# Weights stationary and tokens moving in the queries and in FFN2's gate and up products of a hybrid decoder step

## The chip, the cores and the metric

The kernel runs on all 8 cores of one Trainium2 chip as one program. The metric is the device time in microseconds of the slowest core, the median of several executions.

## The reference

One decoder layer over a prompt of 512 tokens and 8 sample tokens, model width 1024, in float32:

```python
h = h + 0.5 * rms(SwiGLU_1(rms(h)))                     # FFN1, 1024 -> 2816 -> 1024
qA kA vA qB kB vB gA gB = split(rms(h) @ w_in)          # 12 heads of A in 3 groups, 8 heads of B, width 64
oA = merged dilated-window attention of the 3 groups    # over the prompt, or over the sample's cache
oB = stick-breaking attention                           # paged cache for the sample
h = h + rms((sigmoid(gA) * (oA @ p_a) + sigmoid(gB) * (oB @ p_b)) @ w_o)
h = h + 0.5 * rms((silu(u @ w2_gate) * (u @ w2_up)) @ w2_down),  u = rms(h)   # FFN2
```

It returns h for both token groups and the new rows of the key and value caches.

## The kernel before

**Tokens.** Each core owns M = 66 tokens: 64 of the prompt and 2 sample tokens. FFN1 and the keys and values are computed by every core for all N = 512 token columns. Queries, attention outputs, the merge and FFN2 are computed for the 66 own tokens alone. In the arrays of 512 columns the own ones lie four columns apart (OWN_COLS, step RES = 4).

**Precision.** Every f32 operand is split into a high part in f32r (a copy by ScalarE) and a low part (the difference, by VectorE or, in FFN1, by GpSimd). A product is three matmuls: high by high, high by low, low by high (`product`, L1451 to L1453).

**Weights.** They come as a stream of chunks of 1 MB (STREAM), loaded by SP into raw buffers, with up to ten places; a place is loaded again when the low part of the chunk in it has been made. High and low parts have HL = 3 places: ScalarE (`tops`) makes the high part of chunk i in two halves once TensorE is through with chunk i-3, and VectorE (`low`, L978) makes the low part behind it. All engines follow STREAM in an order written out by hand, with semaphores between them.

**Queries.** qb0, qb1 (heads of B) and qa0 to qa2 (of A) are chunks of 8 slices of 128 rows by 256 columns. The 66 tokens are stationary, the 256 weight columns move: rows of tokens come out. ScalarE scales them into q_tok, TensorE transposes them (`turn_queries`, two transposes of 66x128 a chunk), VectorE copies them to q_b or q_a. qb reads its tokens from u_hi and u_lo with step 4; qa reads ux_hi and ux_lo, which GpSimd has copied together.

**FFN2.** It has UPS = 6 blocks of 512 hidden columns (the last has 256). A block has two chunks of gate weights (G), two of up weights (V), each 4 slices of 128 rows by 512 columns, and the two down chunks (D) of the block before. The last block has one narrow G and V, G10 and V10, of 8 slices by 256 columns. Tokens are stationary (`up_rows`); ScalarE takes silu of the gate rows, VectorE multiplies by the up rows into hid_tok, TensorE transposes hid_tok (`turn_hidden`, four transposes a block), ScalarE and VectorE split the result into hid_hi2 and hid_lo2, and the down chunks use those as the stationary operand (`down_rows`, `last_pair`). The factor 1/rms is one number per token row, stat[:, 28].

**Banks.** Every result has a place in one of 8 PSUM banks in a fixed order (`_results`); `wait_full` waits for a result and `wait_read` for its being read. `keep_clock` issues f32 matmuls of ones of 128 columns, START_FILL = 24 at the start and MERGE_FILL = 9 ahead of FFN2; f32 matmuls have two records each in the trace, one per pass.

## Time and profile before

| | |
|---|---|
| median of 3 runs | 657.53 us (656.06 to 733.01) |
| profiled execution, its time | 656.01 us |
| its span, slowest core (core 2) | 654.2 us (all cores 651.0 to 654.2) |
| TensorE busy | 638.7 us, 98% |
| weight loads (PEld) busy | 514.7 us, 79% |
| VectorE, ScalarE, GpSimd busy | 414.7, 284.9, 180.5 us |
| queries of B, of A | 420.4 to 426.4, 476.9 to 485.5 us |
| FFN2's products | 552.6 to 648.5 us |

The profile follows one execution on the slowest core. PE is the matmul side of TensorE and PEld its weight loads, which overlap matmuls. The printed duration of a matmul holds its latency, and matmuls overlap each other, so the time that one takes from its engine is the distance between two starts. A form "128*66 128x512" is a stationary operand of 128 rows and 66 columns and a moving one of 512 columns. PEclk is the share of TensorE's full clock that was granted.

### The profile page before, as it was taken

The page shows a single profiled execution, that of the slowest core. Times are in us where ns is not written, and L with a number is a line of the kernel's source. Part 1 is how long each engine was busy: PE and PEld are TensorE (multiplying, and loading weights), DVE is VectorE, ACT ScalarE, POOL GpSimd, SP SyncE. Part 2 cuts the span into 40 slices and gives each one's busy share as a digit, 9 for nine tenths or more (in the row PEclk, how much of TensorE's full clock was granted, in tenths as well). Part 3 has the DMA queues.
Part 4 walks back from the last instruction along what each step waited for, and adds up shares of the span by engine and source line. Part 5 has one row for each costly group of instructions (what it writes and reads, how often), then busy time and mean ns, then how long its engine had stood idle before and what let it go on. Part 6 is the DMA issues. An engine that isn't in the chain of part 4 may idle for free.

```text
span 654.2 us, 8689 instructions; the slowest of 8 cores (651.0 to 654.2 us)
## 1 busy us (share of the span) xinstructions
PE 638.7 (98%) x3566; PEld 514.7 (79%) x3566; DVE 414.7 (63%) x533; ACT 284.9 (44%) x344; POOL 180.5 (28%) x88
## 2 busy tenths in 40 slices
PE   9999999999999999999999999999999998999995
PEld 8777878787878787878789999999987654555573
DVE  4796363636362626262653598966579588899884
ACT  6641212121212121221211763575476657877783
POOL 0275353535362626353532600010500000000000
PEclk9999999999999999999999999999999999999999
DMA  7993223132313131313231222364599999999940
GB/s 198 305 310 130 108 74 120 66 127 70 124 65 128 66 128 65 129 64 128 65 128 59 72 67 94 130 193 139 167 312 269 325 343 340 349 342 324 347 166 17
DMA packets 20803, 108.83 MB, mean 166 GB/s; under 512 B 3584, under 2 KB 6658, under 8 KB 8666
## 3 DMA queue, kind: packets, MB, share of 16 engines
q1 hardware_dynamic: 19836, 105.50, 49.0%
q0 software_dynamic: 640, 2.10, 1.0%
q10 hardware_dynamic: 288, 0.68, 0.3%
q8 instruction: 28, 0.46, 0.3%
q14 instruction: 11, 0.09, 0.0%
HBM read 107.32 MB, written 0.95 MB: 165 GB/s over the span
## 4 chain that ended last, share of the span: by engine, by line
PE 83%; DVE 11%; DMA 2%; SPq 2%; POOL 1%; issue 1%; DVEq 1%; ACT 1%; POOLq 0%
PE bank L1451 26%; PE bank L1453 25%; PE bank L1452 25%; DVE hid_lo L1045 4%; DMA raw<-w_stream 2%; DVE w_lo L978 2%; SPq L498 1%; DVE x_up L1040 1%; DVE x_up L1035 1%; DVE f L1058 1%; POOL w_lo L568 1%; PE bank L1688 1%; DVE hid_hi L1043 1%; PE bank L1573 1%; PE bank L1705 1%
## 5 line engine op out<-in xcount | busy, mean ns | idle before, releaser
L568 POOL TENSOR_TENSOR w_lo<-raw,w_hi 128x1024 fp32r<-128x1024 f32 x64 | 161.8, 2549 | 198.4 <-ACT w_hi L623 198.4
L1451 PE MATMUL bank<-u_hi,w_hi 128*128 128x512 f32 (+2 forms) x464 | 167.3, 360 | 1.3 <-POOL w_lo L568 1.3
L1453 PE MATMUL bank<-u_hi,w_lo 128*128 128x512 f32 (+2 forms) x464 | 166.1, 358 | 0.0
L1452 PE MATMUL bank<-u_lo,w_hi 128*128 128x512 f32 (+2 forms) x464 | 166.0, 358 | 0.0
L623 ACT ACTIVATE w_hi<-raw 128x2048 fp32r<-128x2048 f32 x34 | 65.3, 1920 | 170.7 <-PE bank L1453 169.8
L978 DVE TENSOR_TENSOR w_lo<-raw,w_hi 128x1024 fp32r<-128x1024 f32 x88 | 103.4, 1219 | 18.5 <-ACT w_hi L633 18.4
L633 ACT ACTIVATE w_hi<-raw 128x1024 fp32r<-128x1024 f32 x88 | 88.3, 1054 | 38.4 <-PE bank L1453 38.1
L1451 PEld LDWEIGHTS bank<-u_hi,w_hi 128*128 128x128 f32 x464 | 87.6, 189 | 14.8 <-POOL w_lo L568 1.7
L1452 PEld LDWEIGHTS bank<-u_lo,w_hi 128*128 128x128 f32 x464 | 87.6, 189 | 12.7 <-issue 0.2
L1453 PEld LDWEIGHTS bank<-u_hi,w_lo 128*128 128x128 f32 x464 | 87.6, 189 | 12.6
L1451 PE MATMUL bank<-hid_hi,w_hi 128*128 128x512 f32 (+1 forms) x192 | 72.5, 377 | 2.0 <-DVE f L1058 1.8
L1035 DVE TENSOR_TENSOR x_up<-bank,rinv 128x512 f32<-128x512 f32 (+1 forms) x24 | 15.5, 647 | 88.9 <-PE bank L1453 88.9
L1452 PE MATMUL bank<-hid_lo,w_hi 128*128 128x512 f32 (+1 forms) x192 | 71.4, 372 | 0.0
L1453 PE MATMUL bank<-hid_hi,w_lo 128*128 128x512 f32 (+1 forms) x192 | 71.3, 372 | 0.0
L1451 PE MATMUL bank<-w_hi,u_hi 128*128 128x256 f32 (+2 forms) x200 | 66.8, 334 | 0.9 <-DVE u_lo L1375 0.9
L1453 PE MATMUL bank<-w_hi,u_lo 128*128 128x256 f32 (+2 forms) x200 | 66.0, 330 | 0.0
L1452 PE MATMUL bank<-w_lo,u_hi 128*128 128x256 f32 (+2 forms) x200 | 65.8, 329 | 0.0
L1058 DVE TENSOR_TENSOR f<-f,bank 128x512 f32<-128x512 f32 (+1 forms) x80 | 49.8, 656 | 21.6 <-PE bank L1453 21.5
L1045 DVE TENSOR_TENSOR hid_lo<-x_up,hid_hi 128x512 fp32r<-128x512 f32 (+1 forms) x24 | 57.3, 2389 | 1.8
L680 ACT ACTIVATE sg<-sg 128x512 f32<-128x512 f32 (+1 forms) x24 | 14.3, 597 | 89.2 <-DVE sg L1028 89.2
L1028 DVE TENSOR_TENSOR sg<-bank,rinv 128x512 f32<-128x512 f32 (+1 forms) x24 | 15.5, 646 | 51.3 <-PE bank L1453 51.2
L1451 PEld LDWEIGHTS bank<-hid_hi,w_hi 128*128 128x128 f32 x192 | 36.2, 188 | 11.8 <-DVE f L1058 5.2
(257 smaller groups left out, 842.6 us busy)
## 6 DMA issues: line engine op xcount, KB each, us to landing
raw<-w_stream SPq DMA_DIRECT2D x78, 1024.0 KB, 7.3
raw_lane<-w_stream SPq DMA_DIRECT2D x5, 1024.0 KB, 14.2
raw_value<-w_stream SPq DMA_DIRECT2D x4, 1024.0 KB, 15.9
raw_late<-w_stream SPq DMA_DIRECT2D x3, 1024.0 KB, 16.0
raw_last<-w_stream SPq DMA_DIRECT2D x3, 1024.0 KB, 16.6
h<-x_t SPq DMA_DIRECT2D x3, 512.0 KB, 8.9
raw<-w_stream SPq DMA_DIRECT2D x6, 256.0 KB, 10.4
raw_once<-w_stream SPq DMA_DIRECT2D x1, 1024.0 KB, 8.4
```

The source lines that it names most:

```text
L568: done = pool.tensor_tensor(w_lo[:, i % HL, cols], w_raw(STREAM[i])[:, cols], w_hi[:, i % HL, cols].bitcast(F32), ALU.subtract)
L623: act.activation(w_hi[:, i % HL, :], w_raw(STREAM[i]), ACT.Copy).then_inc(hi_made, 1)
L633: act.activation(w_hi[:, i % HL, cols], w_raw(c)[:, cols], ACT.Copy).then_inc(hi_made, 1)
L680: act.activation(x, x, ACT.Silu).then_inc(sg_made, 1)
L978: dve.tensor_tensor(w_lo[:, i % HL, cols], w_raw(c)[:, cols], w_hi[:, i % HL, cols].bitcast(F32), ALU.subtract).then_inc(low_made, 1)
L1028: dve.tensor_tensor(x, bank_of(result)[:, 0:x.shape[1]], rinv[:, columns(g)], ALU.mult).then_inc(read_of(result), 1)
L1035: dve.tensor_tensor(x, bank_of(result)[:, 0:x.shape[1]], rinv[:, columns(g)], ALU.mult).then_inc(read_of(result), 1)
L1045: dve.tensor_tensor(hid_lo[where], x, hid_hi[where].bitcast(F32), ALU.subtract).then_inc(hid_made, 1)
L1058: dve.tensor_tensor(f[:, t, at], f[:, t, at], src, ALU.add).then_inc(read_of(result), 1)
L1451: pe.matmul(out, a_hi, x_hi, start=first, stop=False)
L1452: pe.matmul(out, a_hi, x_lo, start=False, stop=False)
L1453: return pe.matmul(out, a_lo, x_hi, start=False, stop=last)
```

## The change

In the queries and in FFN2's gate and up products the operands change places: a tile of 128 weight columns is stationary, and the token columns move. The high and the low part of the tokens lie side by side (u_both, ux_both, u2_both), so that one matmul moves 2 x 66 = 132 columns; each weight tile has two matmuls, with the high and with the low part of the weights, into the same 132 columns of PSUM. The two halves of the result are added afterwards by VectorE (`take_q`, `sum_of_both`). Results come out with the hidden or head columns on partitions, as the next product needs them, so all the transposes of q_tok and hid_tok go. The token factor 1/rms now lies along the free dimension: a matmul of ones by a diagonal ("spread") brings it to all partitions (rinv2). ScalarE and VectorE take their steps in FFN2 in a new order around `tops` and `low`. Gates, keys, values, the merge and the down products stay as they are.

The diff, cut to its core (buffers, semaphores and the waits' names are left out):

```diff
-    for b in range(UPS):
-        order += [(f"Ug{b}", (3, 6)[b % 2])] + [(f"hh{b - 1}", (b - 1) % 2)] * (b > 0) + [(f"Uu{b}", (5, 7)[b % 2])]
-    order += [(f"hh{UPS - 1}", (UPS - 1) % 2), ("D_0", 2), ("D_1", 4)]
+    order += [("spread", 2)]
+    for n in range(2 * UPS):
+        pair = ((3, 5), (6, 7), (0, 1))[n % 3]
+        order += [(f"U{'gu'[n % 2]}{n // 2}_{r}", pair[r]) for r in range(2 if n // 2 < UPS - 1 else 1)]
+    order += [("D_0", 2), ("D_1", 4)]
...
-    u_hi = perm("u_hi", [P, KD, N], F32R)
-    u_lo = perm("u_lo", [P, KD, N], F32R)
+    u_both = perm("u_both", [P, 2, KD, N], F32R)
+    u_hi, u_lo = u_both[:, 0, :, :], u_both[:, 1, :, :]
...
-    ux_hi = after("ux_hi", [P, KD, M], F32R)
-    ux_lo = after("ux_lo", [P, KD, M], F32R)
+    ux_both = after("ux_both", [P, KD, 2, M], F32R)
+    ux_hi, ux_lo = ux_both[:, :, 0, :], ux_both[:, :, 1, :]
...
-    u2_hi = after("u2_hi", [P, KD, M], F32R)
-    u2_lo = after("u2_lo", [P, KD, M], F32R)
+    u2_both = after("u2_both", [P, KD, 2, M], F32R)
+    u2_hi, u2_lo = u2_both[:, :, 0, :], u2_both[:, :, 1, :]
...
-            def q_rows(result, i, before=None):
-                wait_full(act, result)
-                if before:
-                    wait_full(act, before)
-                act.activation(q_tok[:, i % 2, :], bank_of(result)[0:M, 0:CW], ACT.Copy,
-                               scale=rtok[0:M, BLOCKS + 2:BLOCKS + 3]).then_inc(read_of(result), 1)
...
             def silu2_of(b):
-                result, n = f"Ug{b}", up_width(b)
-                wait_full(act, result)
-                act.wait_ge(inverse2, 1)
-                if b >= 2:
-                    wait_read(act, f"Uu{b - 2}")
-                act.activation(silu2[:, b % 2, 0:n], bank_of(result)[0:M, 0:n], ACT.Silu,
-                               scale=stat[0:M, 28:29]).then_inc(read_of(result), 1)
-            def turned_hidden(b):
+                x = sg2[:, b % 2, 0:up_width(b) // P, :]
+                act.wait_ge(gate2_made, b + 1)
+                act.activation(x, x, ACT.Silu).then_inc(silu2_made, 1)
+            def top_hidden(b):
                 n = up_width(b) // P
-                wait_full(act, f"hh{b}")
-                act.activation(hid_hi2[:, 4 * b:4 * b + n, :], tiles(f"hh{b}", n, M), ACT.Copy).then_inc(hid2_top, 1)
+                act.wait_ge(hid2_made, b + 1)
+                act.activation(hid_hi2[:, 4 * b:4 * b + n, :], x_up2[:, b % 2, 0:n, :], ACT.Copy).then_inc(hid2_top, 1)
             for i in range(AT["V1"], len(STREAM)):
-                done = STREAM[i - HL]
-                b = int(done[1:]) // 2 if ends_block(done, "G") else None
-                if STREAM[i] == f"D{BLK - 1}":
-                    turned_hidden(UPS - 1)
-                if b != UPS - 1:
-                    tops(STREAM[i])
-                if b is not None:
-                    silu2_of(b)
-                    if b:
-                        turned_hidden(b - 1)
-                if b == UPS - 1:
-                    tops(STREAM[i])
+                past = STREAM[i - HL - 1]
+                if ends_block(past, "G"):
+                    silu2_of(int(past[1:]) // 2)
+                if ends_block(past, "V"):
+                    top_hidden(int(past[1:]) // 2)
+                if i == len(STREAM) - 1:
+                    top_hidden(UPS - 1)
+                tops(STREAM[i])
...
-            def turned_q(result, dst):
+            dve.reciprocal(rtok[0:M, BLOCKS + 1:BLOCKS + 2],
+                           stat[0:M, 17 + BLOCKS:18 + BLOCKS]).then_inc(rtok_made, 1)
+            dve.tensor_scalar(r_own[:], rinv[:, OWN_COLS], SCALE, None, ALU.mult)
+            def take_q(result, dst):
                 wait_full(dve, result)
-                dve.tensor_copy(dst, tiles(result, 2, M)).then_inc(read_of(result), 1)
+                both = bank_of(result)[:, 0:4 * M].rearrange("p (t a m) -> p t m a", t=2, a=2)
+                dve.tensor_reduce(dst, both, AX.X, ALU.add)
+                drain()
+                dve.tensor_tensor(dst, dst, over_rows(r_own[:], 2), ALU.mult).then_inc(read_of(result), 1)
             low("vb1")
             low("ka0")
-            turned_q("qbt0", q_b[:, 0:2, :])
+            take_q("qb0", q_b[:, 0:2, :])
             low("ka1")
-            turned_q("qbt1", q_b[:, 2:4, :])
+            take_q("qb1", q_b[:, 2:4, :])
...
-                turned_q(f"qat{g}", q_a[:, 2 * g:2 * g + 2, :])
+                take_q(f"qa{g}", q_a[:, 2 * g:2 * g + 2, :])
...
-            dve.reciprocal(stat[0:M, 28:29], stat[0:M, 27:28]).then_inc(inverse2, 1)
+            dve.reciprocal(stat[0:M, 28:29], stat[0:M, 27:28])
             drain()
+            dve.tensor_scalar(diagonal[:], ident[0:M, 0:M], stat[0:M, 28:29], None, ALU.mult).then_inc(diagonal_made, 1)
+            def sum_of_both(which, b, dst):
+                for r in range(-(-up_width(b) // HALF)):
+                    result = f"U{which}{b}_{r}"
+                    wait_full(dve, result)
+                    both = bank_of(result)[:, 0:4 * M].rearrange("p (t a m) -> p t m a", t=2, a=2)
+                    dve.tensor_reduce(dst[:, 2 * r:2 * r + 2, :], both, AX.X, ALU.add).then_inc(read_of(result), 1)
+                drain()
+            def gate2(b):
+                n = up_width(b) // P
+                sum_of_both("g", b, sg2[:, b % 2, :, :])
+                if b == 0:
+                    wait_full(dve, "spread")
+                    dve.tensor_copy(rinv2[:], bank_of("spread")[:, 0:M]).then_inc(read_of("spread"), 1)
+                    drain()
+                x = sg2[:, b % 2, 0:n, :]
+                dve.tensor_tensor(x, x, over_rows(rinv2[:], n), ALU.mult).then_inc(gate2_made, 1)
             def hidden(b):
-                result, n = f"Uu{b}", up_width(b)
-                wait_full(dve, result)
-                wait_read(dve, f"Ug{b}")
-                dve.scalar_tensor_tensor(hid_tok[:, b % 2, 0:n], bank_of(result)[0:M, 0:n], stat[0:M, 28:29],
-                                         silu2[:, b % 2, 0:n], ALU.mult, ALU.mult).then_inc(read_of(result), 1)
+                n = up_width(b) // P
+                x, s = x_up2[:, b % 2, 0:n, :], sg2[:, b % 2, 0:n, :]
+                dve.wait_ge(silu2_made, b + 1)
+                dve.tensor_tensor(s, s, over_rows(rinv2[:], n), ALU.mult)
+                sum_of_both("u", b, x_up2[:, b % 2, :, :])
+                dve.tensor_tensor(x, x, s, ALU.mult).then_inc(hid2_made, 1)
             def low_hidden(b):
                 n = up_width(b) // P
                 dve.wait_ge(hid2_top, b + 1)
                 where = (slice(None), slice(4 * b, 4 * b + n), slice(None))
-                dve.tensor_tensor(hid_lo2[where], tiles(f"hh{b}", n, M), hid_hi2[where].bitcast(F32),
-                                  ALU.subtract).then_inc(read_of(f"hh{b}"), 1)
+                dve.tensor_tensor(hid_lo2[where], x_up2[:, b % 2, 0:n, :], hid_hi2[where].bitcast(F32),
+                                  ALU.subtract).then_inc(hid2_split, 1)
             for i in range(AT["V1"], len(STREAM)):
-                done = STREAM[i - HL]
+                done, past = STREAM[i - HL], STREAM[i - HL - 1]
                 b = int(done[1:]) // 2 if done[0] in "GV" else 0
-                if b < UPS - 1:
-                    low(STREAM[i])
-                if ends_block(done, "G") and b:
-                    low_hidden(b - 1)
-                if b == UPS - 1 and ends_block(done, "G"):
+                if ends_block(past, "V"):
+                    low_hidden(int(past[1:]) // 2)
+                if ends_block(done, "G"):
+                    gate2(b)
+                if ends_block(done, "V"):
                     hidden(b)
-                if b == UPS - 1 and ends_block(done, "V"):
-                    low_hidden(b)
-                elif ends_block(done, "V"):
-                    hidden(b)
-                if b == UPS - 1:
-                    low(STREAM[i])
+                if i == len(STREAM) - 1:
+                    low_hidden(UPS - 1)
+                low(STREAM[i])
...
-            def queries(result, x_hi, x_lo):
+            def queries(result, x_both):
                 wait_split(result)
                 top, low = parts(result, KD)
                 out = begin(result)
-                for k in range(KD):
-                    mm = product(out[0:M, 0:CW], x_hi(k), x_lo(k), top[:, k, :], low[:, k, :], k == 0, k == KD - 1)
+                for t in range(2):
+                    at = slice(t * P, (t + 1) * P)
+                    where = out[:, t * 2 * M:(t + 1) * 2 * M].rearrange("p (a m) -> p a m", a=2)
+                    for k in range(KD):
+                        pe.matmul(where, top[:, k, at], x_both(k), start=(t, k) == (0, 0), stop=False)
+                        mm = pe.matmul(where, low[:, k, at], x_both(k), start=False, stop=(t, k) == (1, KD - 1))
                 end(mm, result)
...
-                queries(f"qb{c}", lambda k: u_hi[:, k, OWN_COLS], lambda k: u_lo[:, k, OWN_COLS])
+                queries(f"qb{c}", lambda k: u_both[:, :, k, OWN_COLS])
             pe.wait_ge(const_in, 6 * 16)
-            turn_queries("qbt0", "qb0", 0)
...
-                queries(f"qa{g}", lambda k: ux_hi[:, k, :], lambda k: ux_lo[:, k, :])
-                if g:
-                    turn_queries(f"qat{g - 1}", f"qa{g - 1}", g - 1)
+                queries(f"qa{g}", lambda k: ux_both[:, k, :, :])
...
-                wait_read(pe, "qat2")
+                wait_read(pe, "qa2")
...
-            def up_rows(kind, b):
-                result = {"G": "Ug", "V": "Uu"}[kind] + str(b)
-                if up_width(b) < N:
-                    rows_part((result,), f"{kind}{2 * b}", KD, u2_hi, u2_lo, 0, True, True)
-                else:
-                    for e in range(2):
-                        pe.wait_ge(u2_split, e + 1)
-                        rows_part((result,), f"{kind}{2 * b + e}", 4, u2_hi, u2_lo, 4 * e, e == 0, e == 1)
-            def turn_hidden(b):
-                wait_read(pe, f"Uu{b}")
-                turn_rows(f"hh{b}", hid_tok[:, b % 2, :], up_width(b) // P)
-            def down_rows(n, only=None):
-                wait_read(pe, f"hh{n // 2}")
-                rows_part(("D_0", "D_1"), f"D{n}", 2, hid_hi2, hid_lo2, 2 * n, n == 0, False, only=only)
+            def up_cols(kind, b):
+                n, chunks = up_width(b) // P, 2 if up_width(b) == N else 1
+                kw = KD // chunks
+                for e in range(chunks):
+                    chunk = f"{kind}{2 * b + e}"
+                    pe.wait_ge(u2_split, e + 1 if chunks == 2 else 2)
+                    wait_split(chunk)
+                    top, low = parts(chunk, kw)
+                    for t in range(n):
+                        r, s = divmod(t, 2)
+                        result = f"U{'gu'[kind == 'V']}{b}_{r}"
+                        out = begin(result) if e == 0 and s == 0 else bank_of(result)
+                        out = out[:, s * 2 * M:(s + 1) * 2 * M].rearrange("p (a m) -> p a m", a=2)
+                        at = slice(t * P, (t + 1) * P)
+                        for k in range(kw):
+                            x = u2_both[:, kw * e + k, :, :]
+                            first, last = (e, s, k) == (0, 0, 0), (e, s, k) == (chunks - 1, 1, kw - 1)
+                            pe.matmul(out, top[:, k, at], x, start=first, stop=False)
+                            mm = pe.matmul(out, low[:, k, at], x, start=False, stop=last)
+                        if s and e == chunks - 1:
+                            end(mm, result)
+                    if e < chunks - 1:
+                        mm.then_inc(part_used, 1)
+            def wait_hidden(b):
+                pe.wait_ge(hid2_split, b + 1)
+            def down_rows(n):
+                wait_hidden(n // 2)
+                rows_part(("D_0", "D_1"), f"D{n}", 2, hid_hi2, hid_lo2, 2 * n, n == 0, False)
             for b in range(UPS):
-                up_rows("G", b)
+                up_cols("G", b)
+                if b == 0:
+                    pe.wait_ge(diagonal_made, 1)
+                    out = begin("spread")
+                    end(pe.matmul(out[:, 0:M], ones[0:M, :], diagonal[:], start=True, stop=True), "spread")
+                up_cols("V", b)
                 if b:
-                    turn_hidden(b - 1)
-                up_rows("V", b)
-                if b == UPS - 1:
-                    down_rows(2 * b - 2, 0)
-                    turn_hidden(b)
-                    down_rows(2 * b - 2, 1)
-                elif b:
                     down_rows(2 * b - 2)
+                if b and b < UPS - 1:
                     down_rows(2 * b - 1)
             last_pair(("D_0", "D_1"), (f"D{BLK - 2}", f"D{BLK - 1}"), hid_hi2, hid_lo2, 2 * (BLK - 2),
-                      awaited=f"hh{UPS - 1}")
+                      awaited=lambda: wait_hidden(UPS - 1))
```

## Rows read from the trace of the kernel before

**Rows 1.** Page, sections 1 and 2: busy time; granted clock in 40 slices.

```profile
PE 638.7 (98%) x3566; PEld 514.7 (79%) x3566; DVE 414.7 (63%) x533; ACT 284.9 (44%) x344; POOL 180.5 (28%) x88
PEclk9999999999999999999999999999999999999999
```

**Rows 2.** Windows: busy us of each engine, then PEclk, DMA share.

```profile
420.30:426.40 6.10, 6.10 (x51) 6.10 (x52) 5.26 (x12) 5.84 (x11) 0.00 (x0) 1.00 0.59 187
552.60:648.50 95.90, 94.85 (x442) 58.22 (x442) 81.52 (x79) 71.88 (x84) 0.00 (x0) 0.98 0.80 273
```

**Rows 3.** Groups by form, TensorE, 552:650: count, busy, mean ns.

```profile
L1451 PE MATMUL bank<-w_hi,u_hi 128*66 128x512 f32 x80 | 32.3, 403 | 0.9 <-DVE u_lo L1375 0.9
L1451 PE MATMUL bank<-w_hi,u_hi 128*66 128x256 f32 x16 | 4.5, 282 | 0.0
L1639 PE MATMUL bank<-ident,hid_tok 66*128 66x66 f32 x22 | 2.3, 224 | 0.0
```

**Rows 4.** Timeline of TensorE in FFN2: start us, duration us, line.

```profile
568.08 0.40 PE L1451 MATMUL bank<-w_hi,u_hi 128*66 128x512 f32 x1
570.84 0.41 PE L1639 MATMUL bank<-ident,hid_tok 66*128 66x66 f32 x4
571.05 0.43 PE L1451 MATMUL bank<-w_hi,u_hi 128*66 128x512 f32 x1
```

**Rows 5.** Timeline of TensorE: qa0 and qa1 start; in qb, 46 matmuls apart.

```profile
476.94 0.28 PE L1451 MATMUL bank<-w_hi,ux_hi 128*66 128x256 f32 x1
479.79 0.28 PE L1451 MATMUL bank<-w_hi,ux_hi 128*66 128x256 f32 x1
...
420.59 0.28 PE L1452 MATMUL bank<-w_lo,u_hi 128*66 128x256 f32 x1
426.27 0.29 PE L1453 MATMUL bank<-w_hi,u_lo 128*66 128x256 f32 x1
```

**Rows 6.** Timeline of the weight loads (PEld): rows of several loads each.

```profile
418.75 0.97 PEld L1666 LDWEIGHTS bank<-ones,acc 128*128 128x128 f32 x8
419.64 0.55 PEld L1667 LDWEIGHTS bank<-ones,acc 128*128 128x128 f32 x2
...
547.76 2.21 PEld L1493 LDWEIGHTS bank<-ones 128*128 128x128 f32 x18
```

**Rows 7.** One line's instructions: the loads of columns that lie four apart.

```profile
L1667 PEld LDWEIGHTS bank<-ones,acc x2: 311/322/332, 419.6 to 419.9; 128*128 128x128 f32 x2
```

**Rows 8.** Groups by form, weight loads, 470:490: mean ns of one.

```profile
L1452 PEld LDWEIGHTS bank<-w_lo,lane_hi 128*128 128x128 f32 x16 | 3.0, 188 | 0.0
L1639 PEld LDWEIGHTS bank<-ident,q_tok 66*128 66x128 f32 x6 | 0.8, 142 | 0.2
```

**Rows 9.** Windows around the start of FFN2 (PEclk is the last but two).

```profile
554.00:557.00 3.00, 3.00 (x10) 1.62 (x9) 3.00 (x4) 1.90 (x4) 0.00 (x0) 0.57 1.02 347
```

**Rows 10.** Groups by form, VectorE, 488:655: mean ns of one.

```profile
L978 DVE TENSOR_TENSOR w_lo<-raw,w_hi 128x1024 fp32r<-128x1024 f32 x62 | 72.9, 1219 | 7.9 <-ACT w_hi L633 7.8
L1398 DVE SCALAR_TENSOR_TENSOR hid_tok<-bank,stat,silu 66x512 f32<-66x512 f32 x5 | 3.7, 742 | 0.0
L1406 DVE TENSOR_TENSOR hid_lo<-bank,hid_hi 128x264 fp32r<-128x264 f32 x5 | 2.1, 426 | 0.1
L1233 DVE TENSOR_REDUCE stat<-sc 128x1 f32<-128x640 f32 x2 | 1.6, 820 | 0.2
L1171 DVE COPY q_a<-bank 128x132 f32<-128x132 f32 x2 | 0.6, 291 | 0.0
```

**Rows 11.** Waits, 480:655: total us, times, longest.

```profile
ACT w_hi L633 <- PE bank L1453: 25.3, 30, 3.2
PE bank L1451 <- DVE w_lo L978: 2.2, 2, 1.3
PE bank L1752 <- DVE q_a L1171: 0.4, 1, 0.4
```

**Rows 12.** Timeline of SP: the last transfer of weights that it issues.

```profile
613.92 0.33 SPq L490 DMA_DIRECT2D raw_value<-w_stream  x1
```

46 lines of the change are left out of this document (20 added, 26 removed).

## The prediction, made before the changed kernel was run

> **What bounds the kernel now.** I read the page first: TensorE is busy for 98% of the span, at full granted clock in nearly every slice [rows 1]. Then I took the two stages that the change touches out with windows. In the first queries (qb, 420.3 to 426.4) TensorE and its weight loads are both busy for the whole 6.10 us; in FFN2 (552.6 to 648.5) TensorE is busy for 94.85 of 95.90 us, VectorE for 81.52, ScalarE for 71.88, and the weight loads for only 58.22 [rows 2]. The waits say the same: ScalarE waits for TensorE to free a weight buffer, and TensorE waits just 2.2 us for weights' low parts [rows 11]. So what a changed stage costs is what its matmul stream costs, as long as VectorE stays below it.
>
> A matmul here shows three quantities, and the start-to-start time tells which of them sets the pace; the printed durations overlap. Moving columns: twelve matmuls of 512 columns, an up chunk, take 570.84 - 568.08 = 2.76 us, 0.230 each [rows 4]; twenty-four of 256 columns take 479.79 - 476.94 = 2.85 us, 0.119 each [rows 5]. That is 0.44 ns a column and hardly any fixed part, so 132 columns would stream in some 0.06 us. Weight columns: eight loads of 128x128, each followed by a matmul of one single column, fill 0.97 us in which the last one's own 0.19 is included: (0.97 - 0.19) / 7 = 0.111 us each [rows 6]. Those matmuls have nothing to stream, so 0.111 is the pace of the weight loads. They are f32 loads; an f32r load of that shape prints 188 ns [rows 8], the 0.19 that I took for the last of the eight, so I take the two as equal. Third, the step between columns, below.
>
> **FFN2, TensorE.** A chunk of gate or up weights (4 slices of 128 rows, 512 columns) is 4 x 3 = 12 matmuls with 66 stationary columns: 2.77 us. There are 20 such chunks (80 rows of each product over 4 slices) and 2 narrow ones of 24 matmuls of 256 columns, 2.85 us [rows 3 to 5]. After, each of the 22 is 32 matmuls: 128 weight columns stationary, 132 moving, a new weight tile every time. Streaming would give 32 x 0.06 = 1.9 us; the loads give 32 x 0.111 = 3.55 us. The slower one rules, because loads run beside the matmul before them but not beside each other. In before the loads were hidden: 66 columns under 512. The change removes a third of the products and doubles the exposed loads.
> The Trainium skill (TensorE: Matmul & The Clock Gate, LDWEIGHTS) puts a load at its column count over 1.2 GHz, by which 128 columns would be 107 ns; the row's 111 agrees.
> Sum: 20 x (3.55 - 2.77) = +15.6; 2 x (3.55 - 2.85) = +1.4; the 22 transposes of hid_tok go, 0.21 us for four [rows 4], -1.2. The added "spread" matmul is one small instruction, 0.1 to 0.2. FFN2: **+15.9 us**. Bounds of the pace: 0.107 (by a matmul of 256 column cycles less its overhead) to 0.119 (the 256-column pace, where both limits meet; the fill's loads, (2.21 - 0.19) / 17 = 0.119, too [rows 5, 6]). This gives +13 to +21.
>
> **FFN2, VectorE and ScalarE.** Per block of six chunks VectorE makes six low parts, 12 x 1.176 = 14.1 us (72.9 us busy for 62). Before, 0.74 + 0.43 = 1.2 more. After: two sums of 264 elements out of PSUM (the reduce of 640 took 0.82, so some 0.43) and a product of 264 elements (0.43, as the subtraction of that size) for the gate; a product, two sums and a product for the up part; the subtraction of 264: 8 x 0.43 = 3.4 [rows 10]. So 17.5 us a block, against TensorE's 4 x 3.55 + 2 x 2.77 = 19.7 after, and 16.8 before. VectorE is covered with 2.2 us to spare, and the cover holds while the tile pace stays above 0.094. Below that VectorE is the bound, at +0.7 a block, some +4 in all, and nothing can come in under it. New waits: VectorE waits for silu2_made ahead of the sums of the up part, with the next low part queued behind it; ScalarE made silu a chunk earlier, so it is there. The low part of chunk i, which stood first in most steps, now stands behind the sums of a block: after chunk i-3 it needs 1.7 + 2.4 = 4.1 us, and TensorE has two chunks, 5.5 us or more, in hand. ScalarE loses its 66x512 silu and works on 264 columns, less than before. At the end, D10's high part stands behind top_hidden on ScalarE: V10's end + 1.2 (sum, product, copy) + 2.0 + 1.2 = 4.4 us, against D8 and half of D9 on TensorE, 4.15: a wait of 0.3 to 0.7, where the shorter of the two waits of before, 2.2 - 1.3 = 0.9, stood: -0.3. DMA: the last weight load is issued at 613.92 [rows 12], 34 us ahead of the end, and a slower TensorE asks for less per us. No cost.
>
> **Queries of A.** qa0 to qa2 read ux_both, contiguous: 3 x (3.55 - 2.85) = +2.1. The scaling and the transposes of all five leave (10 transposes x 0.06 = -0.6). Scores of A now wait until VectorE has done low(g2), then a sum and a product (0.29 each [rows 10]) for qa1 and for qa2: qa2's end + 3.6 + 1.3 = 4.9 us, while TensorE has apply_b and half a gate chunk, 3.7, to do. That wait is 1.2 where it was 0.4 [rows 11]: **+0.8**.
>
> **Queries of B.** qb0 and qb1 move u_both[:, :, k, OWN_COLS], one column in four. No row shows a strided moving operand. Two rows show strided loads: two loads of 128 columns with that step fill 0.55 us, of which one takes 0.32, so they start 0.23 apart: 1.8 ns a column, where contiguous ones take 0.87 [rows 6, 7]; and in qb before, 46 starts span 426.27 - 420.59 = 5.68 us, 0.1235 each, slower than the 0.119 of the contiguous qa although both move 256 contiguous columns [rows 5]: the 66 strided weight columns, 66 x 1.87 ns, are the limit there. Contiguous moving costs 0.44 ns a column, 1.77 ns for four columns, nearly the same 1.8: as if every 16 bytes cost 1.8 ns, however much of them is used. So 132 strided columns would take 132 x 1.84 = 0.243 us, and 64 of them 15.5 us, against 48 x 0.1235 = 5.9: **+9.6**. The other bound is that only the loads count: 64 x 0.111 - 5.9 = +1.2. I take the upper one, since the contiguous moving rows themselves sit on that limit.
> The Trainium skill (SBUF: State Buffer, Door 1: The DMA port swizzle) says that each access in SBUF that crosses into another 16-byte line pays a penalty; the strided loads agree, and by it the upper bound would be the one.
>
> **Sum.** 15.9 + 2.1 - 0.6 + 0.8 + 9.6 - 0.3 = +27.5 us. The profiled execution took 656.01 us with a span of 654.2; that gives 683.5. The median shown, 657.53, is 1.5 higher, the lowest run 656.06; I say **684 us**.
>
> **Rivals.**
> (a) *The strided moving operand is free.* Same as above with +1.2 for qb: 675. For it: VectorE and ScalarE read such steps without a sign of it. Chance 0.13.
> (b) *The loads are not at 0.111.* The transposes of hid_tok load 128 columns too, and four of them take 0.21 us, 0.05 each [rows 4]. If f32r tiles could do 0.06, a chunk would be 1.9 us and TensorE would need 13.2 a block; VectorE's 17.5 then rules: +4 in FFN2, and queries of A 3 x (1.9 - 2.85) = -2.8, of B between -2 and +9.6. From 655 to 668, and the change is **not slower**. It decides below 2.77 / 32 = 0.087 us a tile. Against it: transposes are a form of their own; their load of 128 columns prints 142 ns, not 188 [rows 8]. Chance 0.10, of it 0.01 for faster by over 2%.
> The Trainium skill (TensorE: Matmul & The Clock Gate, Back-to-back issue gap) gives some 81 ns for sustained pairs of load and matmul at 128 columns. By that a chunk would be 2.6 us and this case would hold; the 0.111 of the row speaks against it for f32.
> (c) *The clock falls.* In gate and up stretches the array streams for 0.06 of 0.111 us. At the lower level of 1.2 GHz all TensorE times double: at 554 to 557, after the idle time ahead of FFN2, the granted clock was 0.57 and ten matmuls of 512 columns filled 3 us [rows 9]. If it fell throughout the 22 chunks: 22 x 3.55 = +78 more, 760; if it came back with each pair of down chunks, about half. For it: no long stretch of before runs in this way. Against: qb's stretch was bound by its loads and kept 1.00 [rows 2]. Chance 0.08.
> (d) *f32r with fewer than 256 moving columns runs like f32.* The fill's f32 matmuls of 128 columns come as 18 for 9, two passes of 0.119 each [rows 6], so 0.24 a product. 27 chunks x 32 x 0.13 more = +112, some 795. For it: no f32r matmul of before moves fewer than 256 columns. Against: 512 to 256 scales without a floor. Chance 0.09.
>
> **How the numbers follow.** The forecast has 0.60: +13 to +21 in FFN2, +1.2 kept out of qb, a few us of unseen waits on VectorE: 677 to 695. With (a) 0.13 and (b) 0.10 that is 0.83; (c) and (d), 0.17, lie above 715. The range **662 to 700** leaves out them and the low end of (b). Over 2%, some 13 us, is about what a measurement tells from no change; that line lies at 670.7. Slower 0.90 (forecast, a, c, d), same 0.09, faster 0.01.
>
> **What the profile after would show.** Gate and up tiles 0.11 us apart and weight loads busy for nearly all of those stretches; blocks of FFN2 19.7 us long instead of 16.8; qb tiles 0.24 apart, qa 0.11; no growth of TensorE's wait for w_lo; clock 1.00. A qb pace of 0.11 proves (a), a block of 17.5 with TensorE waiting for w_lo proves (b), a slice of PEclk near 5 proves (c), pace 0.24 in FFN2 proves (d).

## The result, and the profile after

The changed kernel took a median of 708.57 us (705.74 to 714.22 in ten runs) where the kernel before took 656.34 beside it. The ratio is 1.080, with a 95% interval of 1.078 to 1.082: **slower by 8%**. The forecast was 684 us with a range of 662 to 700, so the direction was right and the time lies outside the range by 8.6 us. In some executions, of the kernel before too (737.16 us was its longest of ten), the cores of one die run longer still at a lower clock; the ratios leave those out, and 808.5 and 757.13 us below are of that kind.

The profiled execution took 709.46 us. Its page, sections 1, 2 and 5, stands beside [rows 1]: TensorE has 426 more matmuls, and the granted clock, which was 9 in every slice, has a 6 at the queries and 5, 5, 5, 8 in the first part of FFN2.

```profile
PE 690.3 (98%) x3992; PEld 587.3 (83%) x3992; DVE 429.5 (61%) x574; ACT 281.7 (40%) x339; POOL 180.1 (25%) x88
PEclk9999999999999999999999996999999955589999
...
L1953 PE MATMUL bank<-u_both,w_hi 128*128 128x132 f32 x352 | 101.5, 323 | 0.9 <-DVE u_both L1364 0.9
L1954 PE MATMUL bank<-u_both,w_lo 128*128 128x132 f32 x352 | 101.7, 322 | 0.0
```

The page is that of the slowest core. The view of all cores is the one that opens this case: span and mean granted clock of each.

```profile
core 0: 702.6 us, clock 0.956
core 1: 704.3 us, clock 0.950
core 2: 700.7 us, clock 0.956
core 3: 699.6 us, clock 0.956
core 4: 672.5 us, clock 0.997
core 5: 677.3 us, clock 0.987
core 6: 705.3 us, clock 0.949
core 7: 707.7 us, clock 0.947
```

The eight cores run the same program, and their spans fall into four groups. Core 4 kept its clock and needs 672.5 us, 18.3 more than the 654.2 of before. Core 5 lost it once, cores 0, 2 and 3 once in another place, cores 1, 6 and 7 in both. The time is that of the slowest core. In the 14 executions recorded for this result, 112 spans in all, the mean clock was 0.99 or more in only 9, between 0.98 and 0.99 in 19, and lower in the other 84; there was no execution without a core of the last kind. So this kernel has two costs that have to be read from two cores: core 4 for the change itself, core 7 for what the clock adds.

**Core 4, the clock kept.** The timeline of TensorE: the first tile of qb, the first instruction behind it, the first tile of qa, the first behind it, the first score of A, the start of two blocks of FFN2 and the one wait near the end.

```profile
419.67 0.34 PE L1641 MATMUL bank<-u_both,w_hi 128*128 128x132 f32 x1
427.54 0.29 PE L1681 MATMUL bank<-ident,h 128*66 128x128 f32 x1
477.93 0.23 PE L1641 MATMUL bank<-ux_both,w_hi 128*128 128x132 f32 x1
488.70 0.27 PE L1709 MATMUL bank<-w_t,v_b 128*64 128x64 f32 x1
493.74 0.86 PE L1754 MATMUL bank<-k_a,q_a 64*64 64x384 f32 x4 [1.13 <-DVE q_a L1160]
591.06 0.22 PE L1953 MATMUL bank<-u_both,w_hi 128*128 128x132 f32 x1
610.84 0.23 PE L1953 MATMUL bank<-u_both,w_hi 128*128 128x132 f32 x1
662.41 0.42 PE L1458 MATMUL bank<-w_hi,hid_hi 128*66 128x512 f32 x1 [0.54 <-DVE w_lo L965]
```

The 64 tiles of qb take 7.87 us, 0.123 each; the 96 of qa 10.77, 0.112 each; a block of FFN2 takes 19.78, where it was 16.8. These compare with [rows 4, 5]. VectorE did not become the bound; windows (busy us of PE, PEld, DVE, ACT, POOL, then granted clock, DMA share and GB/s) and groups by form say so, the answers to [rows 2] and [rows 10]:

```profile
556.68:650.45 93.77, 93.77 (x739) 84.91 (x740) 81.94 (x102) 62.03 (x71) 0.00 (x0) 1.00 0.79 270
```

```profile
L965 DVE TENSOR_TENSOR w_lo<-raw,w_hi 128x1024 fp32r<-128x1024 f32 x36 | 42.5, 1221 | 7.7 <-ACT w_hi L641 7.6
...
L1389 DVE TENSOR_REDUCE x_up<-bank 128x132 f32<-128x264 f32 x10 | 3.8, 426 | 0.0
...
L1400 DVE TENSOR_TENSOR sg<-sg,rinv 128x264 f32<-128x264 f32 x5 | 2.2, 434 | 0.5
```

TensorE is busy for every one of the 93.77 us, the loads for 84.91 where before they had 58.22 of 95.90, VectorE for 81.94 where before it had 81.52.

**Core 7, the clock lost.** The same windows for qb, for six of the first eight chunks of FFN2, and for the three blocks behind the first down chunks:

```profile
422.91:435.04 12.13, 12.13 (x67) 12.13 (x66) 7.40 (x15) 5.76 (x10) 0.00 (x0) 0.58 0.59 207
577.68:618.68 41.00, 41.00 (x194) 41.00 (x194) 18.88 (x25) 14.21 (x16) 0.00 (x0) 0.50 0.50 184
626.20:685.60 59.40, 59.40 (x458) 52.72 (x457) 50.63 (x61) 38.03 (x42) 0.00 (x0) 1.00 0.65 216
```

At 0.50, the level of 1.2 GHz, 192 tiles take 41.00 us, 0.2135 each, twice the 0.112 of core 4. TensorE and its loads are busy for the whole of that window and nothing waits, so no pause keeps the clock down. How it got there has to be read further ahead. The same core around the first tile of qb (422.91) and around the first tile of FFN2 (565.82):

```profile
419.00:423.00 4.00, 4.00 (x35) 4.00 (x34) 3.91 (x7) 0.00 (x0) 0.00 (x0) 1.00 0.30 88
423.00:427.00 4.00, 4.00 (x28) 4.00 (x27) 4.00 (x11) 3.75 (x8) 0.00 (x0) 0.74 0.61 248
...
560.00:568.00 8.00, 6.47 (x52) 5.54 (x50) 5.46 (x12) 5.84 (x10) 0.00 (x0) 1.00 1.01 349
568.00:576.00 8.00, 8.00 (x41) 8.00 (x41) 5.96 (x8) 3.12 (x5) 0.00 (x0) 0.52 1.02 340
```

At qb TensorE was busy without a break before the fall. Ahead of FFN2 it was not: of the 3 us from 563 to 566 it was idle for 1.53, and the clock fell 2.5 us behind the first tile. Core 4 had the same pause (idle for 1.52 of the 3.18 us ahead of its first tile) and kept 1.00 for all 28.86 us of its first eight chunks.

The clock is back with the first pair of down chunks, and the three blocks behind it take 19.80 us each, as in core 4. Against core 4, core 7 is 35.2 us longer, in order of time: 3.2 by the first tile of qb, from a stretch that the change does not touch (at 32 to 44 TensorE is idle for 2.1 us and the clock is at 0.86); 5.9 from there to FFN2, nearly all of it in qb and what follows directly; 24.0 in the first eight chunks (52.86 for 28.86); 2.0 in the first pair of down chunks.

```profile
32.00:44.00 12.00, 9.86 (x36) 7.78 (x36) 11.43 (x11) 4.87 (x4) 9.58 (x5) 0.86 0.78 291
```

### The profile page after: what moved, and what is told of

Its sections match the earlier page's. It is cut to its first block, busy times and chain, and to the rows that moved or that the text cites. A ratio compares the mean times of both kernels' runs of the same rounds, so it can differ in the third digit from the quotient of the medians.

```text
span 707.7 us, 9569 instructions; the slowest of 8 cores (672.5 to 707.7 us)
## 1 busy us (share of the span) xinstructions
PE 690.3 (98%) x3992; PEld 587.3 (83%) x3992; DVE 429.5 (61%) x574; ACT 281.7 (40%) x339; POOL 180.1 (25%) x88
## 4 chain that ended last, share of the span: by engine, by line
PE 83%; DVE 10%; DMA 2%; SPq 2%; ACT 1%; DVEq 1%; issue 1%; POOL 1%; POOLq 0%
PE bank L1458 21%; PE bank L1459 20%; PE bank L1460 20%; PE bank L1953 7%; PE bank L1954 7%; DVE hid_lo L1032 4%; DMA raw<-w_stream 2%; DVE w_lo L965 2%; PE bank L1642 2%; PE bank L1641 2%; SPq L506 1%; DVE x_up L1027 1%; DVE x_up L1022 1%; DVE f L1045 1%; POOL w_lo L576 1%
## 5 line engine op out<-in xcount | busy, mean ns | idle before, releaser
L1458 PE MATMUL bank<-u_both,w_hi 128*128 128x512 f32 (+2 forms) x464 | 168.1, 362 | 2.5 <-POOL w_lo L576 2.1
L1459 PE MATMUL bank<-u_both,w_hi 128*128 128x512 f32 (+2 forms) x464 | 166.8, 359 | 0.0
L1460 PE MATMUL bank<-u_both,w_lo 128*128 128x512 f32 (+2 forms) x464 | 166.6, 359 | 0.0
L1953 PE MATMUL bank<-u_both,w_hi 128*128 128x132 f32 x352 | 101.5, 323 | 0.9 <-DVE u_both L1364 0.9
L1458 PEld LDWEIGHTS bank<-u_both,w_hi 128*128 128x128 f32 x464 | 87.9, 189 | 16.8 <-POOL w_lo L576 2.6
L1954 PE MATMUL bank<-u_both,w_lo 128*128 128x132 f32 x352 | 101.7, 322 | 0.0
L1459 PEld LDWEIGHTS bank<-u_both,w_hi 128*128 128x128 f32 x464 | 88.0, 190 | 12.9 <-issue 0.2
L1460 PEld LDWEIGHTS bank<-u_both,w_lo 128*128 128x128 f32 x464 | 88.0, 190 | 12.7
L1953 PEld LDWEIGHTS bank<-u_both,w_hi 128*128 128x128 f32 x352 | 84.0, 239 | 1.4 <-DVE u_both L1364 1.0
L1954 PEld LDWEIGHTS bank<-u_both,w_lo 128*128 128x128 f32 x352 | 84.1, 239 | 0.2
```

The source lines that it names most:

```text
L1458: pe.matmul(out, a_hi, x_hi, start=first, stop=False)
L1459: pe.matmul(out, a_hi, x_lo, start=False, stop=False)
L1460: return pe.matmul(out, a_lo, x_hi, start=False, stop=last)
L1953: pe.matmul(out, top[:, k, at], x, start=first, stop=False)
L1954: mm = pe.matmul(out, low[:, k, at], x, start=False, stop=last)
```

## The experiments

**The theory** to be tested: the clock goes to its lower level in long runs of tiles in which a load of 128 weight columns stands over few moving columns, though TensorE never pauses; this costs some 26 to 28 us in FFN2 and 6 to 7 at qb on the slowest core. **The rivals:** the new sums, waits and order on VectorE cost the time and the clock only follows; the dip at FFN2's start (0.57 in before too [rows 9]) is what is not recovered from; or the clock is lost wherever such tiles begin, not just in a long run.

The runs were made on three chips, and those on one chip share the runs of the kernel before. Chip 1: q_only, f_only, f_wide, f_fill (before: 655.94). Chip 2: all_wide, f_narrow, q_near (before: 667.68). Chip 3: f_early, f_wide_b, f_only_b, f_narrow_b (before: 657.93).

**1. q_only: the five query chunks alone changed.**

```diff
-                queries(f"qa{g}", lambda k: ux_hi[:, k, :], lambda k: ux_lo[:, k, :])
+                queries(f"qa{g}", lambda k: ux_both[:, k, :, :])
```

> The change in the five query chunks alone; FFN2 as before. Loads-and-clock theory: a core that keeps its clock ends 4 us later than before (qb 64 tiles at 0.123 against 48 matmuls at 0.1235 is +1.9, qa 96 at 0.112 against 72 at 0.119 is +2.2, wait and transposes near zero), and in some cores the granted clock falls to 0.50 for some 14 us from qb on, +7 more: slowest core about 666. Rival theory, that the clock falls only through what FFN2 does: no fall at qb, about 660.

Median 672.72 us (666.93 to 685.83), ratio 1.025, interval 1.018 to 1.032. The profiled execution had spans of 657.7 to 665.1. A window behind the start of qb, in core 4 and then in core 7 of that execution:

```profile
424.00:428.00 4.00, 4.00 (x21) 4.00 (x20) 3.00 (x4) 1.71 (x2) 0.00 (x0) 0.50 0.72 262
```

```profile
424.00:428.00 4.00, 4.00 (x36) 4.00 (x35) 3.00 (x4) 2.10 (x3) 0.00 (x0) 1.00 0.52 195
```

In the same 4 us, one core executes 21 matmuls and the other 36. Six of eight cores lost the clock there, two did not; the difference of their spans, 661.7 and 657.7, is 4 us, and 7.4 between the extremes of all eight. The queries alone are slower by 11 us in the profiled execution; core 7's 657.7, without the clock's part, is 4 us above the 653.4 that the same core had in the profile of before. Here the forecast ran a little low against the median, and the interval is wide enough to leave open whether the queries alone cost more than 2%.

**2. f_only: FFN2's gate and up chunks alone changed.**

```diff
-                up_rows("G", b)
+                up_cols("G", b)
```

> The change in FFN2's gate and up products alone; queries as before. Loads-and-clock theory: +14 us in a core that keeps its clock (span about 668), +28 more in those whose clock falls to 0.50 during the first eight chunks: slowest core about 698 to 700. Rival, that the fall in FFN2 follows from the fall at the queries: no core falls, about 670.

Median 699.2 us (698.69 to 716.88) against 655.94. All eight cores of the profiled execution lost the clock in the first eight chunks (0.50 at 560 to 600), with spans of 693.0 to 697.0. So FFN2 alone carries some 43 of the 52 us (699.2 - 655.9, of 708.6 - 656.3).

**3. f_wide: f_only with 252 columns moving beneath a tile.** The product is given its neighbours' columns as well, into a wider place of the bank whose excess nobody reads. The instructions on the other engines stay the same in number and size. One thing more differs: the first tile has to wait for the whole of u2_both, so the idle time just ahead of it is 1.45 us in place of 0.87 (core 4 of either kernel). In the last of the eight slices there are only 132 columns left to move.

```diff
-                            x = u2_both[:, kw * e + k, :, :]
+                            at0 = (kw * e + k) * 2 * M
+                            wide = min(252, KD * 2 * M - at0)
+                            x = u2_both[:].rearrange("p k a m -> p (k a m)")[:, at0:at0 + wide]
```

> FFN2 alone changed, and each gate and up matmul moves 252 columns in place of 132 (all but those of the last slice): the 120 after its own ones too, whose sums land in PSUM columns that nobody reads. The loads are the same in number and size. If the clock falls because the array moves few columns: no fall, pace 0.118 in place of 0.111 (22 chunks x 32 x 0.006, +4.5 us), slowest core about 674. If it falls for another reason (the steady loading of weights, or the idle time ahead of FFN2): the fall stays, about 703.

Median 675.84 us (675.27 to 676.36), ratio 1.030, interval 1.028 to 1.032. TensorE does **more** and the kernel is 23 us faster than f_only. Core 0, the first eight chunks:

```profile
556.00:582.00 26.00, 26.00 (x227) 26.00 (x226) 19.92 (x28) 16.44 (x18) 0.00 (x0) 1.00 1.00 340
```

227 matmuls in 26 us are 0.115 each, at full clock. By the starts in its timeline the first eight chunks take 29.99 us (28.86 in core 4 of the changed kernel) and the gate and up chunks of a block 14.81 (14.24), so the wider tiles cost 3 us in all; with these, holding the clock is worth 23.4 + 3 = 26 us. VectorE's work is the same in both kernels, so the first rival falls.

The second rival, the dip at FFN2's start, is half of the answer. Core 0 with 132 columns (f_only_b, the kernel of f_only on chip 3), then core 0 of f_wide:

```profile
548.00:552.00 4.00, 2.48 (x23) 2.01 (x21) 3.45 (x9) 3.24 (x7) 0.00 (x0) 1.00 0.98 322
552.00:556.00 4.00, 4.00 (x25) 4.00 (x24) 4.00 (x5) 3.09 (x5) 0.00 (x0) 0.61 1.00 350
556.00:560.00 4.00, 4.00 (x20) 4.00 (x20) 2.17 (x4) 2.01 (x2) 0.00 (x0) 0.50 1.00 332
...
548.00:552.00 4.00, 1.89 (x17) 1.43 (x15) 3.55 (x9) 3.46 (x5) 0.00 (x0) 1.00 1.01 336
552.00:556.00 4.00, 4.00 (x23) 4.00 (x23) 4.00 (x4) 2.48 (x5) 0.00 (x0) 0.57 0.98 330
556.00:560.00 4.00, 4.00 (x37) 4.00 (x36) 2.14 (x5) 2.02 (x2) 0.00 (x0) 1.00 1.01 330
```

Both lose the clock behind the half-idle 4 us ahead of FFN2, as 3 of 8 cores of the kernel before do and 5 of 8 in f_wide. With 252 columns it is back 3.4 us later; with 132 it stays at 0.50 until dense work comes. In the four profiled executions that have 132 columns in the first chunks of FFN2 (the changed kernel, f_only, f_only_b, f_fill), 28 of 32 cores fell, and each fall began (read from windows of 1 us) between 0.2 us before the first tile and 2.6 us behind it. The other four cores held 1.00 for as long as the tiles ran. So a long run of these tiles did not bring the clock down in FFN2; it kept the clock down once the pause had let it fall.

**4. f_fill: f_only with dense work in the middle.** After the first four chunks come 24 products of the all-ones matrix, f32, into a bank that nobody reads.

```diff
                 up_cols("V", b)
+                if b == 0:
+                    keep_clock(bank_of("D_1"), 24)
```

> FFN2 alone changed, and after the first four chunks (gate and up of block 0) 24 f32 matmuls of ones, 5.7 us at full clock, stand in the matmul stream. If a dense stretch is what brings the clock back (as the down chunks seem to do): low stretches end there, the loss halves to about 14 us and the slowest core is at 656 + 14 + 6 + 14 = 690; cores that had not fallen by then don't fall at all. If the low clock lasts for a set time, or for the whole of the first eight chunks, whatever runs: about 705.

Median 691.2 us (689.78 to 737.64; interval of the ratio 1.049 to 1.055), close to the forecast 690, and 8 us faster than f_only although 6.7 us of work were added. Windows of core 0, ahead of the filler, across it (579.5 to 586.2) and behind:

```profile
556.00:576.00 20.00, 20.00 (x96) 20.00 (x95) 9.21 (x13) 7.72 (x8) 0.00 (x0) 0.50 0.96 346
576.00:584.00 8.00, 8.00 (x46) 8.00 (x46) 4.66 (x8) 2.32 (x3) 0.00 (x0) 0.61 0.40 141
584.00:620.00 36.00, 36.00 (x300) 33.81 (x300) 24.76 (x29) 19.03 (x21) 0.00 (x0) 1.00 0.71 238
```

The second four chunks are the same code as the first four and hold the clock: 128 tiles in 14.33 us. What the core did just before decides here, not which code it runs: dense products and no pause stand ahead of the second four.

**5. all_wide: the whole change with 252 columns in FFN2.** The edit of f_wide, on the changed kernel.

> The whole change, with 252 moving columns in FFN2's gate and up products in place of 132 (the sums of the added columns are read by nobody); the queries keep their 132. If the three parts add up: +4 for the queries, +14 for FFN2's loads and +4.6 for the wider matmuls in a core that keeps its clock (span 677), +6 where the clock falls at qb, none in FFN2: slowest core about 684 to 686. If the wide form only held because the queries had kept the clock up, the fall comes back: over 700.

Median 696.98 us, ratio 1.043, interval 1.041 to 1.046, where the parts foretold 1.043 to 1.046. The times themselves are higher because this chip lowered the clock in other places as well. Core 0, in dense chunks ahead of everything that the change touches:

```profile
16.00:48.00 32.00, 32.00 (x128) 26.18 (x127) 25.52 (x28) 19.91 (x24) 15.29 (x6) 0.88 0.90 307
```

So the ratio is what can be compared. The fall at qb is left in it (core 0 has 0.59 at 424 to 432, core 7 1.00), as the edit leaves the queries alone. In FFN2 this chip grants 0.91 at 580 to 620 to the wide tiles, and 0.85 to the unchanged FFN2 of q_near in the same window, both in core 0; that loss comes with the chip and not with the tiles. all_wide is still slower than before.

**6. f_narrow and f_narrow_b: f_only with 66 columns.** The token columns' low part is left out of the products of gate and up, and VectorE copies where it summed.

```diff
-                            x = u2_both[:, kw * e + k, :, :]
+                            x = u2_both[:, kw * e + k, 0, :]
```

> FFN2 alone changed, and each gate and up matmul moves 66 columns, the high part of the tokens alone (the products with the tokens' low part are left out; VectorE copies in place of adding). If the loads set the pace: 0.111 a tile as with 132 columns, block 19.8 us. If streaming shares in it: under 0.10, and the block falls towards 17.5. If few moving columns are what the clock falls for, it falls at least as often and as long as with 132, perhaps in later blocks too: slowest core 698 or more.

> FFN2 alone changed, the low part of the token columns left out, 66 columns beneath each tile, as f_narrow, beside f_only_b on the same chip. If the columns beneath a load set whether the clock holds, it falls again in every later block, as on the other chip, with a span of 730 to 740, while f_only_b falls once; if the chip made the difference between f_only and f_narrow, both have the same stretches of low clock and the same span within 5 us. At the full clock a tile costs 0.111 in both.

f_narrow had 740.39 and 808.5 us in its two runs (before 667.68), f_narrow_b 737.77 and 757.13 (before 657.93), with f_only_b at 698.8 beside the latter. Half the moving columns, and 39 us slower. The first eight chunks, then the block behind the first, second and third pair of down chunks, core 0 of f_narrow_b:

```profile
565.00:600.00 35.00, 35.00 (x166) 35.00 (x166) 14.92 (x19) 12.80 (x15) 0.00 (x0) 0.50 0.59 207
615.00:635.00 20.00, 20.00 (x100) 20.00 (x99) 9.52 (x12) 6.33 (x7) 0.00 (x0) 0.52 0.58 211
646.00:666.00 20.00, 20.00 (x99) 20.00 (x98) 9.64 (x12) 6.33 (x7) 0.00 (x0) 0.51 0.62 211
676.00:696.00 20.00, 20.00 (x116) 20.00 (x115) 10.72 (x13) 7.04 (x8) 0.00 (x0) 0.62 0.00 1
```

The clock comes back with each pair of down chunks and is lost again in each block, 2.8 to 6.2 us behind its first tile in the eight cores, with TensorE busy throughout. f_only gets through the same 14 us of tiles at 1.00. With 66 columns, then, no pause is needed. At the lower level, 192 tiles take 40.96 us with 66 columns and 41.00 with 132, 0.213 each: the loads set the pace there too, and the number of columns has no part in it. Ahead of those falls the 66-column tiles run at the full level for a few us, and there they are 0.111 to 0.112 apart (core 2, 614.06 to 620.20), as expected.

**7. q_near: qb moves 66 neighbouring columns a part.** Otherwise q_only; queries of B are made from other tokens.

```diff
-                queries(f"qb{c}", lambda k: u_both[:, :, k, OWN_COLS])
+                queries(f"qb{c}", lambda k: u_both[:, :, k, 0:M])
```

> The change in the queries alone, and qb moves 66 neighbouring columns of each part in place of those that lie four apart (so its queries are those of other tokens). My recorded price for the step, 1.84 ns a column, would have given 0.243 a tile, and 0.123 was seen; if the step costs anything, the pace falls to the 0.112 of qa (-0.7 us over 64 tiles); if not, it stays at 0.123 and something else holds qb. The fall of the clock at qb stays, in about half of the cores: slowest core about 667.

675.34 and 676.16 us against 667.68. All eight cores of the profiled execution lost the clock at qb. Ahead of the fall, core 7:

```profile
422.63 0.28 PE L1625 MATMUL bank<-u_both,w_lo 128*128 128x132 f32 x1
...
424.41 0.27 PE L1625 MATMUL bank<-u_both,w_lo 128*128 128x132 f32 x1
```

Sixteen steps from start to start in 1.78 us, 0.111 each, where the strided columns had 0.123. So the step of 16 bytes costs 0.012 a tile, 0.7 us in the whole of qb, and it has no part in the fall.

**8. f_early, beside f_wide_b and f_only_b: wide tiles in the first eight chunks only.** This tests the last rival.

```diff
-                            wide = min(252, KD * 2 * M - at0)
+                            wide = min(252, KD * 2 * M - at0) if b < 2 else 2 * M
```

> FFN2 alone changed; the first eight chunks of gate and up (blocks 0 and 1) move 252 columns beneath each weight tile, the 14 chunks behind them 132. Theory: the clock falls only in the long run of loads with few columns beneath them that has no down chunk in it (28.7 us), so wide tiles there are enough and the runs of 14.2 us between the down chunks keep the clock: granted clock 0.99 or more from 556 us on in all cores, and 14 x 32 tiles at 0.112 in place of 0.118, 3 us less than with 252 columns throughout, so a ratio of 1.025 where that has 1.030. Rival: the clock falls wherever tiles of 132 columns begin; then it is at 0.50 in block 2, the ratio 1.045 to 1.06.

> FFN2 alone changed, 252 columns beneath every tile, as f_wide, beside f_early on the same chip. Ratio 1.030, 3 us above f_early by the theory, and 10 to 20 us below it by the rival.

> FFN2 alone changed, 132 columns, as f_only, on the same chip as the others of this call. The clock is at 0.50 from near the start of FFN2 to the first pair of down chunks and at 1 from there to the end on every core, spans near 695. If this chip lowers its clock more readily than the first, it falls in later blocks too, and the span is above 700.

f_early: 675.97 us, ratio 1.027, interval 1.024 to 1.030. f_wide_b: 677.07, ratio 1.029, 1.026 to 1.032. f_only_b: 698.8, with spans of 693.5 to 697.0 in seven cores that lost the clock and 668.2 in the one that did not. Core 0 of f_early, wide tiles and the next two blocks:

```profile
556.00:584.00 28.00, 28.00 (x243) 28.00 (x242) 21.89 (x29) 16.43 (x18) 0.00 (x0) 1.00 1.00 339
589.60:603.80 14.20, 14.20 (x129) 14.20 (x128) 11.38 (x12) 8.36 (x9) 0.00 (x0) 1.00 0.99 330
609.40:623.60 14.20, 14.20 (x129) 14.20 (x128) 11.42 (x13) 8.36 (x9) 0.00 (x0) 1.00 0.98 325
```

Tiles of 132 columns, 128 in 14.24 us, run at full clock in each block between dense stretches. The clock is not lost wherever such tiles begin. This does not show that the length of a run matters, which was the theory's other half: these tiles start behind dense down chunks and not behind a pause, and cores that had no dip held twice as long a run (28.86 us in core 4 of the changed kernel). The intervals of f_early and f_wide_b overlap, so the gain of narrow tiles there is not shown; it should be 2 us and not the 3 that I expected, since a wide tile costs 14.81 / 128 = 0.116 and not 0.118.

No version of the moved form beat the kernel before. The best one, f_early, is 2.7% slower. Most of that is the price of the loads: the one core of f_only_b that kept its clock has a span of 668.2 us, where the cores of the kernel before have 651 to 657 on that chip.

Of the theory this much is shown: in FFN2 the few columns beneath each load keep a fallen clock down, and more columns (f_wide, f_early) or dense work (f_fill, the down chunks) bring it back. What it said of a long run of tiles as the trigger is not borne out. The falls began within 3 us of the first tile, behind the pause in FFN2 and without one at qb. No version with more columns at qb was run, so that few columns bring the clock down there is argued; the nearest case that shows it is f_narrow_b, whose blocks of 66 columns fell without a pause where blocks of 132 did not.

## Why the prediction was wrong, step by step

Each term, as predicted and as core 4 has it:

| step | predicted | measured, clock kept |
|---|---|---|
| gate and up at the load pace | 0.111 a tile | 0.111 to 0.112 |
| block of FFN2 | 19.7 us | 19.78 |
| queries of A | +2.1 | 10.77 - 3 x 2.85 = +2.2 |
| scores of A wait | 1.2 for 0.4 | 1.13 for 0.39 |
| last wait for w_lo | 0.3 to 0.7 for 0.9 | 0.54 for 0.96 |
| sum of 264 elements, VectorE | 0.43 | 0.425 |
| qb, strided moving | +9.6, 0.243 a tile | 7.87 - 6.01 = +1.9, 0.123 a tile |
| clock | 1.00 | 0.50 in one or two stretches of most cores |

**FFN2's term held.** From its first tile to the end core 4 needs 672.5 - 556.68 = 115.8 us where before needed 654.2 - 552.6 = 101.6, +14.2. The first six chunks of before had cost 18.2 us in place of 6 x 2.77 = 16.6, because of its own dip [rows 4, 9]; without that 1.6 the change costs 15.8, where 15.9 - 0.3 was forecast. The argument that a third fewer products does not pay when it uncovers twice the loads was right in size as well. Rival (d) is out, as no tile took 0.24 at the full clock. So is (b): no tile was below 0.111, and the 81 ns of the Trainium skill (TensorE: Matmul & The Clock Gate, Back-to-back issue gap) for pairs of load and matmul at 128 columns did not show in any stretch here.

**The term of qb was mis-sized by 7.7 us.** The step that failed is "as if every 16 bytes cost 1.8 ns, however much of them is used": the price of strided weight loads [rows 6, 7] was carried over to the moving operand. The moving side took at most 0.123 / 132 = 0.93 ns a column at that step, half as much, and neighbouring columns were 0.012 a tile faster. Both ends of the bound had been stated, and the wrong one was taken; on this point rival (a), 675 us, was nearly right (+1.2 for a measured +1.9). The Trainium skill (SBUF — State Buffer, Door 1: The DMA port swizzle) has every crossing into another 16-byte line pay a penalty. The trace agrees that there is a penalty, 0.123 for 0.111 a tile. If the stream sets the 0.123, a strided moving column costs 0.93 ns where a contiguous one costs 0.44, about double, as with loads; the mistake was to carry over the loads' 1.8 ns itself and not the factor. At the lower clock level, where the loads take 0.213 us, the strided tiles of core 7 are 0.213 apart as well and the step costs nothing.

**The clock's step failed, and it alone put the time outside the range.** Rival (c) had the mechanism, too few columns streaming, and 0.08 of the chance. With qb corrected the sum is 683.5 - 7.7 = 675.8, and core 4 stands at 672.5 plus the 1.8 that lies around the slowest span; core 7 needs 35 us more than core 4, and 32 of them lie behind the first tile of qb, where the clock fell. The two errors have opposite signs, so it is luck that the forecast missed by 25 us and not by 33. The argument against (c) was that "qb's stretch was bound by its loads and kept 1.00" [rows 2]. That stretch was no like case: beneath each of its loads 256 columns streamed, and no long stretch of before let 132 columns stream for some 0.06 of every 0.111 us, as the new ones do. f_wide shows the difference directly: at nearly the same load pace, 252 columns let a fallen clock come back within 7 us, and 132 columns did not before dense work came. Rows 9 had the fall itself, behind the idle time ahead of FFN2; the prediction did not ask whether the new tiles would let the clock recover as the 512-column products did. An absence of like rows in before should have widened the range, not closed the case.
(c)'s two prices were 760 us if the clock fell throughout and about half of that 78 if it came back with each pair of down chunks. Neither is what happened: it came back with the first pair and stayed, in blocks whose 14.2 us of such tiles follow dense down chunks without a pause. The other half of the surprise is that it is not the same for all cores. A core loses the clock at qb or not, and likewise in FFN2; with eight cores the slowest has nearly always lost it in both.

## What to carry to other kernels

Before turning a product round so that the small operand moves, compare the load's time with the streaming time beneath it; where the load is longer, the load's pace times the number of tiles is the new cost, and it can be read from any row where loads stand over one-column matmuls. Then ask what stands ahead of such a stretch, and how long it runs without dense work: behind a half-idle stretch the clock fell within 2.6 us of the first tile in 28 of 32 cores, and the 28.9 us of tiles that followed cost 26 us on the slowest core, more than the change itself with the clock kept. More moving columns, or 5.5 to 6.7 us of dense work in between, gave the clock back. Read the view of all cores before the page of the slowest one, as a clock that falls in some cores only shows there at once.

## What the runs showed of the hardware

- TensorE's clock stayed at 1.2 GHz (granted clock 0.50) with TensorE and its loads busy for 41.00 of 41.00 us, in tiles of 132 columns; in tiles of 252 columns a fallen clock was back after 3.4 us in f_wide and after 3.4 to 6.8 us in f_wide_b.
- What the engine did before a fall was not the same everywhere. Ahead of FFN2 it was idle for about half of 3 us. At qb (4 of 8 cores of the changed kernel, 6 of q_only, 8 of q_near, 5 of all_wide) it was busy without a break: 1.5 us of products with one moving column, then tiles of 132 columns, and the fall 1.0 to 2.9 us into them. The tiles of qa, 10.8 us of them behind products of 256 columns, lost it in no core of those of the changed kernel or of q_only. In f_narrow_b the blocks of 66 columns lost it behind dense down chunks. The Trainium skill (TensorE: Matmul & The Clock Gate, Why this matters for your kernels) ties such falls to idle gaps between bursts. The falls ahead of FFN2 agree with it; those at qb and in f_narrow_b had no gap ahead, and there the measurement decides.
- The pace of a tile is that of its loads at either level, 0.111 and 0.2135 us, with 66 columns or 132 neighbouring ones; with 252 it was 0.116 at the full level. Loads slow down with the clock, by 1.9.
- Chips differ. The kernel before took 655.94, 657.93 and 667.68 us on chips 1, 3 and 2, and on chip 2 the mean clock of its cores was 0.964 to 0.986. Ratios on one chip compare; times across chips do not.
- Left open: which of two cores with the same work loses the clock, at qb and behind the pause ahead of FFN2. In q_only six of eight lost it at qb, in q_near, on another chip, all eight; no row here tells them apart beforehand. Whether the one-column products ahead of qb have a part in its fall was not tested.
